# Score products in blocks of one kind, a fox bias in fp32r, the gates in a chain of their own, and new times for the plan's parts

## Chip, cores and metric

The kernel runs on 1 core of one Trainium2 chip. The metric is device time in microseconds from start to end of one execution. Before the change the median of 3 runs is 1596.17 us (1596.13 to 1596.81).

## What is computed

The reference is a stack of transformer parts on 256 tokens of width 1024, batch 1, all in fp32:

- `first_block`, two layers. Each has two SwiGLU FFNs (1024 to 2816 and back) with normed outputs. Between them layer 0 has a gMLP mixer, layer 1 multi-head latent attention (mla): 8 heads, keys of 128 plus 64 rotated columns, values of 128.
- `second_block`, one layer: FFN, a mixing layer, FFN. The mixing layer projects the normed input with `w_in` and has two attentions of 8 heads of 64 columns, each gated and projected, their sum projected again.

The two attentions and mla are causal and go over blocks of 128 queries. Block 0 has 128 keys, block 1 has 256. Cut to the scores:

```python
# mla
sc = q_nope @ k_nope.T + q_rope @ k_rope.T
# forgetting attention (fox); cum = cumsum(log_sigmoid(ff + b_forget))
logits = q @ k.T * scale + cum[:, :, start:end, None] - cum[:, :, None, :end]
# sparse attention (dsa): the 64 best keys by an index score, with a bias by distance
score  = sum_h w[t, h] * relu(q_idx[t, h] @ k_idx[s])
logits = q @ k_sel.T * scale + rel_bias[bucket]
```

## The kernel before

**Weights.** Each weight matrix is cut into units of up to 1024 columns. SyncE loads a unit into a ring of 5 `w_raw` buffers. ScalarE rounds it to fp32r as `w_hi` (line 1277 with a gain, 1269 without), VectorE takes the remainder as `w_lo` (line 1513 or 1508), both in rings of 10. TensorE multiplies each unit with both 128-token blocks in three fp32r products, hi by hi, hi by lo and lo by hi (`product3`, lines 982 to 984). SyncE's load of unit j waits until `w_lo` of unit j-5 is made.

**Plan.** The order of all work on all engines is written out ahead by the class `Plan`. It walks through the units in the order of TensorE and keeps a clock for each engine. Everything that is no unit is a cue of a chain. A cue has parts, each an engine and a duration in the table `PARTS`, and a part is put into its engine's order once the plan's clocks say that its input is ready. A chain belongs to token block 0 or 1, or to neither (the number 2). Before the last unit of a group for block b the plan calls `finish(b)`: it lets its TensorE clock pass, with no unit put in, until all chains of that block are through. Chains of the number 2 are not waited for there. On the chip nothing of the plan's clocks is left. Each engine works through its list and waits on semaphores, TensorE too. Two PSUM banks (`tbank`) take transposes, three pairs of banks take products. `TURNS` names the part after which a transpose's bank is free.

**Attention.** A group is (stage, block b, g): four heads. It has four cues.

- `att0`: scores on TensorE (`att_scores`), then VectorE adds the mask and takes the maximum (lines 1753 to 1769)
- `att1`: ScalarE's exponential (line 1402), VectorE's division by the sum (lines 1776, 1778)
- `att2`: transposes (line 972) and their copies out of PSUM (lines 1784, 1410)
- `att3`: the product with the values (line 1201), then the hi and lo parts of the output (lines 1284, 1522)

In `att_scores` the heads go in pairs: the first products of two heads, their second products, then the same for the other two. The tiles and array rows of the products:

| stage | first product | second product |
|---|---|---|
| mla | line 1154, fp32, 128 rows | line 1164, fp32, 64 rows |
| fox | line 1156, fp32, 64 rows | line 1167, fp32, 8 rows: a column of the unit matrix by `ncumT`, the negated running sum |
| dsa | line 1159, fp32, 64 rows | line 1171, fp32, 128 rows: the flipped unit matrix by the bias rows |

The two heads of a pair use the upper and the lower 64 rows where a product has 64. The index products of dsa (`index`, line 1221) have one product a head, over 64 rows, all four in a row. An fp32 matmul counts twice in the profile, an fp32r one once.

**Gates of fox.** The first group of the mixing layer (`iq_small`, `dk`, `ikT`) also brings the forget gates: `lf1` (VectorE, ScalarE's Exp), `lf2` (VectorE, ScalarE's Ln), `lf3` (VectorE, six small instructions), in one chain that belongs to its block. `cum` (lines 1228, 1230) is the running sum over tokens on TensorE, `cumT` its transpose, which VectorE negates into `ncumT`, [8, 256] (line 1856). After that first group TensorE goes on with the units of fk, fq, fv, dq, then the gate and branch units.

Of the kernel before, what the change touches and what calls it, by code (L numbers as in the profile page):

```python
# [8 lines left out]
F32 = mybir.dt.float32  # L9
F32R = mybir.dt.float32r  # L10
# [5 lines left out]
P = 128  # L16
# [93 lines left out]
def matmuls(columns, n):  # L110
# [4 lines left out]

PARTS = {
# [3 lines left out]
    "post": [("ACT", 1.55), ("DVE", 0.2), ("POOL", 0.8, "side"), ("DVE", 1.5)], "h_add": [("DVE", 1.5)],  # L120
# [12 lines left out]
    "att3": ([("PE", 0.9), ("ACT", 0.6), ("DVE", 0.69)], [("PE", 1.75), ("ACT", 0.6), ("DVE", 0.69)]),  # L133
    "iq_small": [("ACT", 0.69), ("DVE", 0.9), ("ACT", 0.45), ("DVE", 0.2), ("POOL", 0.8)],
    "dk": [("DVE", 0.5), ("PE", 0.44), ("ACT", 0.6)], "ikT": [("PE", 0.22), ("ACT", 0.56)], "lf1": [("DVE", 0.5), ("ACT", 1.6)],
    "lf2": [("DVE", 0.2), ("ACT", 1.6)], "lf3": [("DVE", 1.3)],
    "index": ([("PE", 0.9), ("ACT", 0.6)], [("PE", 0.96), ("ACT", 1.05)]), "index_sum": ([("DVE", 1.4)], [("DVE", 1.9)]),
    "top": ([("DVE", 0.6)], [("DVE", 0.9)]), "sel": [("DVE", 0.7)], "cum": [("PE", 0.3), ("DVE", 0.15)],
    "cumT": [("PE", 0.15), ("DVE", 0.3)], "head_square": [("ACT", 0.69), ("DVE", 0.85), ("POOL", 2.3)],
    "head_norm": [("DVE", 1.4)], "head_turn": [("PE", 0.44), ("ACT", 0.6)], "fv": [("ACT", 0.69)], "gate": [("ACT", 1.4)],  # L140
# [4 lines left out]
         "dk": 2, "ikT": 1, "cumT": 1, "head_turn": 1, "mT": 2}  # L145
# [48 lines left out]
class Plan:  # L194
# [312 lines left out]
def build(nc, d, out):  # L507
    ctx = ExitStack()
    with ctx:
# [83 lines left out]
        with ExitStack() as scope:  # L593
# [7 lines left out]
            ncumT = sb("x_ncumT", [8, TOK], F32, scope)  # L601
# [255 lines left out]
        for b in range(NB):  # L857
            plan.chain(2, plan.seen("lf3", b), ("cum", b), ("cumT", b))
# [9 lines left out]
        def first_items(b):  # L868
            return [("iq_small", b), ("dk", b), ("ikT", b), ("lf1", b), ("lf2", b), ("lf3", b)]
# [94 lines left out]
        def pe_program(e):  # L964
# [163 lines left out]
            def att_scores(stage, b, g, slot):  # L1128
# [20 lines left out]
                for c in range(2):  # L1149
                    two = [s[:, score_slot(2 * c + r), :] for r in range(2)]  # L1150
                    for r in range(2):
                        h_, rr = 4 * g + 2 * c + r, slice(64 * r, 64 * r + 64)
                        if stage == "mla":
                            e.matmul(two[r], qT[:, h_, cols(b)], kT[:, h_, 0:nk], start=True, stop=False, skip_group_check=True)  # L1154
                        elif stage == "fox":
                            e.matmul(two[r], fqT[rr, 2 * g + c, cols(b)], fkT[rr, 2 * g + c, 0:nk], start=True, stop=False,  # L1156
                                     skip_group_check=True)
                        else:
                            e.matmul(two[r], dqT[rr, 2 * g + c, cols(b)], dkT[rr, 0:nk], start=True, stop=False,  # L1159
                                     skip_group_check=True)  # L1160
                    for r in range(2):
                        h_, rr = 4 * g + 2 * c + r, slice(64 * r, 64 * r + 64)
                        if stage == "mla":
                            ins = e.matmul(two[r], qrT[rr, 2 * g + c, cols(b)], krT[rr, 0:nk], start=False, stop=True,  # L1164
                                           skip_group_check=True)
                        elif stage == "fox":
                            ins = e.matmul(two[r], ident[0:8, h_:h_ + 1].broadcast_to([8, P]), ncumT[:, 0:nk], start=False,  # L1167
                                           stop=True, skip_group_check=True)
                        else:
                            at = (2 * c + r + 1) * TOK  # L1170
                            ins = e.matmul(two[r], flip, (bias1, bias2)[g][:, at - nk:at], start=False, stop=True,  # L1171
                                           skip_group_check=True)
# [84 lines left out]
        def act_program(e):  # L1257
# [196 lines left out]

            def index(b, q):
# [30 lines left out]
            def mT_part(s, b):  # L1486
# [7 lines left out]
                      "lf1": lf1, "lf2": lf2, "index": index, "head_square": head_square, "head_turn": head_turn, "fv": fv_part,  # L1494
# [7 lines left out]
        def dve_program(e):  # L1502
# [290 lines left out]
            def iq_small(b):  # L1793
# [4 lines left out]
                if b == 0:  # L1798
# [10 lines left out]
                                       op1=ALU.add).then_inc(pairs.sem(event), 1)  # L1809

# [280 lines left out]
```

## Time and profile before

| | us |
|---|---|
| median of 3 runs | 1596.17 |
| the profiled execution | 1595.55 |
| its span, first to last instruction | 1593.7 |
| TensorE busy, matmuls | 1575.1 |
| VectorE busy | 962.6 |
| ScalarE busy | 810.1 |
| GpSimd busy | 61.9 |

The span is shorter than the execution's time by what lies before the first and after the last instruction. A matmul's duration goes from its start to its modelled end, and the next one starts before that end, so matmul durations overlap. Starts do not. Idle time of an engine is shown with what ended it.

### The profile page before, as it was taken

The page shows a single profiled execution, that of the slowest core. Times are in us where ns is not written, and L with a number is a line of the kernel's source. Part 1 is how long each engine was busy: PE and PEld are TensorE (multiplying, and loading weights), DVE is VectorE, ACT ScalarE, POOL GpSimd, SP SyncE. Part 2 cuts the span into 40 slices and gives each one's busy share as a digit, 9 for nine tenths or more (in the row PEclk, how much of TensorE's full clock was granted, in tenths as well). Part 3 has the DMA queues.
Part 4 walks back from the last instruction along what each step waited for, and adds up shares of the span by engine and source line. Part 5 has one row for each costly group of instructions (what it writes and reads, how often), then busy time and mean ns, then how long its engine had stood idle before and what let it go on. Part 6 is the DMA issues. An engine that isn't in the chain of part 4 may idle for free.

```text
span 1593.7 us, 19785 instructions
## 1 busy us (share of the span) xinstructions
PE 1575.1 (99%) x7742; PEld 1301.4 (82%) x7742; DVE 962.6 (60%) x1258; ACT 810.1 (51%) x1075; POOL 61.9 (4%) x87
## 2 busy tenths in 40 slices
PE   7999999999999999999999999999999999999998
PEld 5888888888888888888888888888888777888887
DVE  6665468666463775537676553755558887666542
ACT  5544455356453655436555543644447654455431
POOL 2000011000000100001000000000002100000000
PEclk9999999999999999999999999999999999999999
DMA  8764576456564575545256564655566344565551
GB/s 257 245 198 159 190 233 203 153 185 211 175 204 150 175 241 167 202 150 185 92 185 225 169 201 146 196 187 185 170 180 189 109 132 133 175 208 188 170 170 67
DMA packets 129997, 285.17 MB, mean 179 GB/s; under 512 B 15522, under 2 KB 30112, under 8 KB 129904
## 3 DMA queue, kind: packets, MB, share of 16 engines
q1 hardware_dynamic: 126784, 275.37, 53.4%
q0 software_dynamic: 2640, 7.59, 1.7%
q8 instruction: 62, 1.02, 0.3%
q10 hardware_dynamic: 480, 0.93, 0.2%
q14 instruction: 31, 0.25, 0.1%
HBM read 282.78 MB, written 1.06 MB: 178 GB/s over the span
## 4 chain that ended last, share of the span: by engine, by line
PE 97%; DVE 1%; ACT 1%; DMA 0%; issue 0%; POOL 0%; SPq 0%; DVEq 0%; ACTq 0%
PE ps L982 30%; PE ps L984 30%; PE ps L983 30%; PE ps L972 4%; PE ps L1201 1%; PE ps L1054 0%; DMA w_raw<-in_ffn_w_up 0%; PE ps L1171 0%; PE ps L1167 0%; PE ps L1154 0%; PE ps L1164 0%; PE ps L1159 0%; PE ps L1156 0%; DVE w_lo L1513 0%; PE ps L1221 0%; ACT w_hi L1277 0%
## 5 line engine op out<-in xcount | busy, mean ns | idle before, releaser
L1513 DVE SCALAR_TENSOR_TENSOR w_lo<-w_raw,gcol,w_hi 128x1024 fp32r<-128x1024 f32 (+4 forms) x412 | 448.8, 1121 | 236.2 <-ACT w_hi L1277 235.3
L982 PE MATMUL ps<-w_hi,nT_hi 128*128 128x512 f32 (+2 forms) x1504 | 576.0, 383 | 3.2 <-DVE w_lo L1513 1.7
L984 PE MATMUL ps<-w_hi,nT_lo 128*128 128x512 f32 (+2 forms) x1504 | 563.9, 375 | 0.0
L983 PE MATMUL ps<-w_lo,nT_hi 128*128 128x512 f32 (+2 forms) x1504 | 562.9, 374 | 0.0
L1277 ACT ACTIVATE w_hi<-w_raw,gcol 128x1024 fp32r<-128x1024 f32 (+4 forms) x412 | 406.8, 1018 | 237.6 <-PE ps L984 229.4
L1508 DVE TENSOR_TENSOR w_lo<-w_raw,w_hi 128x1024 fp32r<-128x1024 f32 x172 | 208.7, 1224 | 201.2 <-ACT w_hi L1269 199.9
L982 PEld LDWEIGHTS ps<-w_hi,nT_hi 128*128 128x128 f32 x1504 | 283.7, 189 | 52.5 <-DVE w_lo L1513 3.0
L984 PEld LDWEIGHTS ps<-w_hi,nT_lo 128*128 128x128 f32 x1504 | 283.4, 188 | 51.9
L983 PEld LDWEIGHTS ps<-w_lo,nT_hi 128*128 128x128 f32 x1504 | 284.1, 189 | 46.6
L1269 ACT ACTIVATE w_hi<-w_raw 128x1024 fp32r<-128x1024 f32 x172 | 180.7, 1058 | 205.2 <-PE ps L984 204.5
L982 PE MATMUL ps<-w_hi,f_hT_hi 128*128 128x512 f32 x528 | 209.0, 396 | 0.0
L984 PE MATMUL ps<-w_hi,f_hT_lo 128*128 128x512 f32 x528 | 208.4, 395 | 0.0
L983 PE MATMUL ps<-w_lo,f_hT_hi 128*128 128x512 f32 x528 | 208.2, 394 | 0.0
L984 PEld LDWEIGHTS ps<-w_hi,f_hT_lo 128*128 128x128 f32 x528 | 99.0, 188 | 23.5
L983 PEld LDWEIGHTS ps<-w_lo,f_hT_hi 128*128 128x128 f32 x528 | 99.0, 188 | 23.3
L982 PEld LDWEIGHTS ps<-w_hi,f_hT_hi 128*128 128x128 f32 x528 | 99.0, 188 | 22.9
L1284 ACT ACTIVATE f_hT_hi<-ps 128x512 fp32r<-128x512 f32 (+1 forms) x72 | 40.5, 563 | 74.8 <-PE ps L972 74.8
L1575 DVE SCALAR_TENSOR_TENSOR f_th<-f_th,stat,ps 128x512 f32<-128x512 f32 (+1 forms) x72 | 50.3, 699 | 38.7 <-ACT f_th L1309 38.7
L1309 ACT ACTIVATE f_th<-ps,stat 128x512 f32<-128x512 f32 (+1 forms) x72 | 47.1, 654 | 40.1 <-PE ps L984 36.2
L1522 DVE SCALAR_TENSOR_TENSOR f_hT_lo<-ps,f_hT_hi 128x512 fp32r<-128x512 f32 (+1 forms) x72 | 46.4, 644 | 24.6 <-ACT f_hT_hi L1284 24.0
L1284 ACT ACTIVATE nT_hi<-ps 128x512 fp32r<-128x512 f32 x40 | 23.9, 598 | 61.4 <-PE ps L972 51.6
L1977 POOL TENSOR_TENSOR stat<-stat,half 128x1 f32<-128x1 f32 x20 | 15.4, 772 | 900.5 <-DVE stat L1584 842.4
(285 smaller groups left out, 1040.1 us busy)
## 6 DMA issues: line engine op xcount, KB each, us to landing
w_raw<-in_ffn_w_gate SPq DMA_DIRECT2D x264, 256.0 KB, 3.0
w_raw<-in_ffn_w_up SPq DMA_DIRECT2D x264, 256.0 KB, 3.9
w_raw<-in_ffn_w_down SPq DMA_DIRECT2D x132, 512.0 KB, 4.2
w_raw<-in_w_in SPq DMA_DIRECT2D x36, 512.0 KB, 4.2
w_raw<-in_gmlp_w_in SPq DMA_DIRECT2D x32, 512.0 KB, 5.2
w_raw<-in_gmlp_w_out SPq DMA_DIRECT2D x16, 512.0 KB, 4.1
w_raw<-in_mla_w_o SPq DMA_DIRECT2D x8, 512.0 KB, 3.9
w_raw<-in_w_out SPq DMA_DIRECT2D x8, 512.0 KB, 4.8
```

The source lines that it names most:

```text
L972: ins = e.transpose(bank(i, n * P, P)[0:t.shape[1], :], t, ident[0:t.shape[0], 0:t.shape[0]])
L982: e.matmul(dst, x[0], w[0], start=start, stop=False, skip_group_check=True)
L983: e.matmul(dst, x[0], w[1], start=False, stop=False, skip_group_check=True)
L984: return e.matmul(dst, x[1], w[0], start=False, stop=stop, skip_group_check=True)
L1269: e.activation(w_hi[:, j % SPLIT, 0:a * w], w_raw[:, j % RAW, 0:a * w], ACT.Copy).then_inc(hi_made.sem, hi_made.mark(j))
L1277: ins = e.activation(w_hi[:, j % SPLIT, at], w_raw[:, j % RAW, at], ACT.Copy, scale=gcol[:, row:row + 1])
L1284: e.activation(dst[0][:, kt0:kt0 + n, cols(b)], src, ACT.Copy, scale=scale).then_inc(hi_out.sem, hi_out.mark(event))
L1309: e.activation(th[f][:, b, 0:g.n], G, ACT.Silu, scale=r_(b)).then_inc(tanh_made.sem, tanh_made.mark(("silu", f, s, b)))
L1508: e.tensor_tensor(w_lo[:, j % SPLIT, 0:a * w], w_raw[:, j % RAW, 0:a * w], hi.bitcast(F32), ALU.subtract).then_inc(lo_made.sem, lo_made.ma ...
L1513: ins = e.scalar_tensor_tensor(out=w_lo[:, j % SPLIT, at], in0=w_raw[:, j % RAW, at], scalar=gcol[:, row:row + 1], in1=hi[:, at].bitcast(F ...
L1522: e.scalar_tensor_tensor(out=dst[1][:, kt0:kt0 + n, cols(b)], in0=src, scalar=scale, in1=dst[0][:, kt0:kt0 + n, cols(b)].bitcast(F32), op0 ...
L1575: e.scalar_tensor_tensor(out=th[f][:, b, 0:n], in0=th[f][:, b, 0:n], scalar=r_(b), in1=two[1][:, 0:n], op0=ALU.mult, op1=ALU.mult).then_in ...
```

## The change

1. `PARTS`: new durations for `post`, `ln_affine`, `mix_u`, `ql_out`, `att1`, `iq_small`, `dk`, `index`, `index_sum`, `cumT`, `head_square`, `head_norm`; `att0` and `att3` have them by stage. `cumT` gets a ScalarE part.
2. `lf1`, `lf2`, `lf3` go from the first group's chain to the chain of `cum` and `cumT`, which is of no block and starts when `ikT` is seen.
3. `att_scores`: the first products of all four heads, then the four second ones. Only the first two (one in each bank) start with the flag that clears the bank.
4. Fox's second product is one fp32r matmul over 128 rows. `ncumT` becomes [128, 256] fp32r, all zero but for the rounded part in rows 0 to 7 (ScalarE) and the remainder in rows 32 to 39 (VectorE). `pick` has ones in rows h and 32 + h of column h. Both are filled in `iq_small(0)` on VectorE.

```diff
-    "post": [("ACT", 1.55), ("DVE", 0.2), ("POOL", 0.8, "side"), ("DVE", 1.5)],
+    "post": [("ACT", 1.3), ("DVE", 0.2), ("POOL", 0.8, "side"), ("DVE", 1.5)],
...
-    "ln_affine": [("DVE", 1.4)], "mix": [("PE", 1.8)], "mix_u": [("DVE", 2.8)],
+    "ln_affine": [("DVE", 1.5)], "mix": [("PE", 1.8)], "mix_u": [("DVE", 2.25)],
...
-    "att0": ([("PE", 1.7), ("DVE", 1.9)], [("PE", 1.9), ("DVE", 3.0)]), "att1": ([("ACT", 2.2), ("DVE", 0.9)], [("ACT", 2.8), ("DVE", 1.45)]),
+    "att0 mla": ([("PE", 1.75), ("DVE", 1.65)], [("PE", 2.9), ("DVE", 2.7)]),
+    "att0 fox": ([("PE", 1.15), ("DVE", 2.0)], [("PE", 1.65), ("DVE", 3.0)]),
+    "att0 dsa": ([("PE", 1.55), ("DVE", 1.65)], [("PE", 2.75), ("DVE", 2.7)]),
+    "att1": ([("ACT", 1.75), ("DVE", 0.9)], [("ACT", 2.2), ("DVE", 1.45)]),
...
-    "iq_small": [("ACT", 0.69), ("DVE", 0.9), ("ACT", 0.45), ("DVE", 0.2), ("POOL", 0.8)],
+    "iq_small": [("ACT", 0.69), ("DVE", 1.3), ("ACT", 0.35), ("DVE", 0.2), ("POOL", 0.8)],
...
-            plan.chain(2, plan.seen("lf3", b), ("cum", b), ("cumT", b))
+            plan.chain(2, plan.seen("ikT", b), ("lf1", b), ("lf2", b), ("lf3", b), ("cum", b), ("cumT", b))
...
-            return [("iq_small", b), ("dk", b), ("ikT", b), ("lf1", b), ("lf2", b), ("lf3", b)]
+            return [("iq_small", b), ("dk", b), ("ikT", b)]
...
+                for k in range(4):
...
+                    e.matmul(s[:, score_slot(k), :], q, keys, start=k < 2, stop=False, skip_group_check=True)
+                for k in range(4):
+                    h_, rr = 4 * g + k, slice(64 * (k % 2), 64 * (k % 2) + 64)
+                    if stage == "mla":
+                        q, keys = qrT[rr, h_ // 2, cols(b)], krT[rr, 0:nk]
+                    elif stage == "fox":
+                        q, keys = pick[:, h_:h_ + 1].broadcast_to([P, P]), ncumT[:, 0:nk]
+                    else:
+                        q, keys = flip, (bias1, bias2)[g][:, (k + 1) * TOK - nk:(k + 1) * TOK]
+                    ins = e.matmul(s[:, score_slot(k), :], q, keys, start=False, stop=True, skip_group_check=True)
...
+            def cumT_part(b):
+                event = ("cumT", b)
+                e.wait_ge(turned_out.sem, turned_out.after(event))
+                e.wait_ge(dve_out.sem, dve_out.after("pick"))
+                e.activation(ncumT[0:8, cols(b)], bank(6 + tbank.place(event), 0, P)[0:8, :], ACT.Copy,
+                             scale=-1.0).then_inc(hi_out.sem, hi_out.mark(event))
...
+                if b == 0:
+                    e.tensor_scalar(ncumT[:, :], mask, 0.0, None, ALU.mult)
+                    e.tensor_tensor(pick[:, :], ident[:, 0:8], ident[:, 32:40], ALU.add).then_inc(dve_out.sem, dve_out.mark("pick"))
...
-                e.wait_ge(turned_out.sem, turned_out.after(event))
-                e.tensor_scalar(ncumT[:, cols(b)], bank(6 + tbank.place(event), 0, P)[0:8, :], -1.0, None,
-                                ALU.mult).then_inc(tbank.sem(event), 1)
+                e.wait_ge(hi_out.sem, hi_out.after(event))
+                e.scalar_tensor_tensor(out=ncumT[32:40, cols(b)], in0=bank(6 + tbank.place(event), 0, P)[0:8, :], scalar=-1.0,
+                                       in1=ncumT[0:8, cols(b)].bitcast(F32), op0=ALU.mult,
+                                       op1=ALU.subtract).then_inc(tbank.sem(event), 1)
```

## Rows read from the trace of the kernel before

**Rows 1.** The page: busy time of each engine, and TensorE's granted clock in 40 slices

```profile
PE 1575.1 (99%) x7742; PEld 1301.4 (82%) x7742; DVE 962.6 (60%) x1258; ACT 810.1 (51%) x1075; POOL 61.9 (4%) x87
...
PEclk9999999999999999999999999999999999999999
```

**Rows 2.** The page: the chain that ended last, by engine

```profile
PE 97%; DVE 1%; ACT 1%; DMA 0%; issue 0%; POOL 0%; SPq 0%; DVEq 0%; ACTq 0%
```

**Rows 3.** Waits of TensorE: for whom, us in total, times, longest us

```profile
PE ps L982 <- DVE nT_lo L1522: 1.5, 1, 1.5
PE ps L1228 <- DVE x_lf L1847: 1.2, 1, 1.2
PE ps L972 <- DVE work L1906: 0.8, 1, 0.8
PE ps L982 <- ACT m_kT L1370: 0.7, 1, 0.7
PE ps L1201 <- DVE m_p L1784: 0.6, 1, 0.6
```

**Rows 4.** Windows: stretch, length; busy PE, PEld, DVE, ACT, POOL; clock; DMA

```profile
1230.00:1350.00 120.00, 118.02 (x649) 89.13 (x648) 98.93 (x186) 64.88 (x132) 9.14 (x5) 1.00 0.37 113
```

**Rows 5.** Timeline of TensorE, mla scores: start us, us, what, shape, count

```profile
771.31 0.71 PE L1154 MATMUL ps<-m_kT,m_qT 128*128 128x128 f32 x4
771.95 0.49 PE L1164 MATMUL ps<-krT,m_qrT 64*128 64x128 f32 x4
772.37 1.13 PE L1154 MATMUL ps<-m_kT,m_qT 128*128 128x256 f32 x4
773.43 0.70 PE L1164 MATMUL ps<-krT,m_qrT 64*128 64x256 f32 x4
774.06 1.13 PE L1154 MATMUL ps<-m_kT,m_qT 128*128 128x256 f32 x4
```

**Rows 6.** Timeline of TensorE, index products and what follows them

```profile
1217.72 0.28 PE L983 MATMUL ps<-w_lo,nT_hi 128*128 128x208 f32 x1
1217.83 0.27 PE L984 MATMUL ps<-w_hi,nT_lo 128*128 128x208 f32 x1
1218.04 0.71 PE L1221 MATMUL ps<-x_ikT,x_dqT 64*128 64x128 f32 x8
1218.68 0.50 PE L982 MATMUL ps<-w_hi,nT_hi 128*128 128x512 f32 x1
1219.02 0.39 PE L983 MATMUL ps<-w_lo,nT_hi 128*128 128x512 f32 x1
1219.25 0.40 PE L984 MATMUL ps<-w_hi,nT_lo 128*128 128x512 f32 x1
...
1230.40 1.14 PE L1221 MATMUL ps<-x_ikT,x_dqT 64*128 64x256 f32 x8
1231.46 0.66 PE L972 MATMUL ps<-cst,work 128*128 128x128 f32 x4
```

**Rows 7.** Timeline of TensorE, first and next start of two fox groups

```profile
1255.43 0.49 PE L1156 MATMUL ps<-x_fkT,x_fqT 64*128 64x128 f32 x4
...
1257.55 0.66 PE L972 MATMUL ps<-cst,work 128*128 128x128 f32 x4
...
1263.62 0.70 PE L1156 MATMUL ps<-x_fkT,x_fqT 64*128 64x256 f32 x4
...
1266.99 0.65 PE L972 MATMUL ps<-cst,x_p 128*128 128x128 f32 x4
```

**Rows 8.** Timeline of TensorE, fp32r products of 256 columns

```profile
769.88 0.28 PE L984 MATMUL ps<-w_hi,m_ql_lo 128*128 128x256 f32 x1
770.00 0.28 PE L982 MATMUL ps<-w_hi,m_ql_hi 128*128 128x256 f32 x1
```

**Rows 9.** Timeline of VectorE behind iq_small(0), and at cumT(1)

```profile
1212.41 0.15 DVE L1680 TENSOR_SCALAR stat<-stat 128x1 f32<-128x1 f32 x1 [1.83 <-ACT work L1429]
...
1241.46 0.27 DVE L1856 TENSOR_SCALAR x_ncumT<-ps 8x128 f32<-8x128 f32 x1
```

More of the change, by code:

```diff
@@ L119 @@
     "nT": [("PE", 0.44), ("ACT", 0.55), ("DVE", 0.64)], "measure": [("ACT", 1.2), ("DVE", 0.15), ("POOL", 1.0)],
-    "post": [("ACT", 1.55), ("DVE", 0.2), ("POOL", 0.8, "side"), ("DVE", 1.5)], "h_add": [("DVE", 1.5)],
+    "post": [("ACT", 1.3), ("DVE", 0.2), ("POOL", 0.8, "side"), ("DVE", 1.5)], "h_add": [("DVE", 1.5)],
     "plain_add": [("DVE", 1.5)], "silu": [("ACT", 0.64), ("DVE", 0.7)], "hT": [("PE", 0.44), ("ACT", 0.55), ("DVE", 0.64)],
@@ L134 @@
-    "iq_small": [("ACT", 0.69), ("DVE", 0.9), ("ACT", 0.45), ("DVE", 0.2), ("POOL", 0.8)],
-    "dk": [("DVE", 0.5), ("PE", 0.44), ("ACT", 0.6)], "ikT": [("PE", 0.22), ("ACT", 0.56)], "lf1": [("DVE", 0.5), ("ACT", 1.6)],
+    "att3 mla": ([("PE", 0.9), ("ACT", 0.6), ("DVE", 0.69)], [("PE", 1.75), ("ACT", 0.6), ("DVE", 0.69)]),
+    "att3 fox": ([("PE", 0.65), ("ACT", 0.4), ("DVE", 0.42)], [("PE", 1.1), ("ACT", 0.4), ("DVE", 0.42)]),
+    "att3 dsa": ([("PE", 0.65), ("ACT", 0.4), ("DVE", 0.42)], [("PE", 1.1), ("ACT", 0.4), ("DVE", 0.42)]),
@@ L136 @@
+    "iq_small": [("ACT", 0.69), ("DVE", 1.3), ("ACT", 0.35), ("DVE", 0.2), ("POOL", 0.8)],
+    "dk": [("DVE", 0.8), ("PE", 0.44), ("ACT", 0.6)], "ikT": [("PE", 0.22), ("ACT", 0.56)], "lf1": [("DVE", 0.5), ("ACT", 1.6)],
     "lf2": [("DVE", 0.2), ("ACT", 1.6)], "lf3": [("DVE", 1.3)],
-    "index": ([("PE", 0.9), ("ACT", 0.6)], [("PE", 0.96), ("ACT", 1.05)]), "index_sum": ([("DVE", 1.4)], [("DVE", 1.9)]),
+    "index": ([("PE", 0.7), ("ACT", 0.6)], [("PE", 0.9), ("ACT", 0.95)]), "index_sum": ([("DVE", 1.5)], [("DVE", 2.1)]),
@@ L138 @@
     "top": ([("DVE", 0.6)], [("DVE", 0.9)]), "sel": [("DVE", 0.7)], "cum": [("PE", 0.3), ("DVE", 0.15)],
-    "cumT": [("PE", 0.15), ("DVE", 0.3)], "head_square": [("ACT", 0.69), ("DVE", 0.85), ("POOL", 2.3)],
-    "head_norm": [("DVE", 1.4)], "head_turn": [("PE", 0.44), ("ACT", 0.6)], "fv": [("ACT", 0.69)], "gate": [("ACT", 1.4)],
+    "cumT": [("PE", 0.15), ("ACT", 0.3), ("DVE", 0.3)], "head_square": [("ACT", 0.69), ("DVE", 0.9), ("POOL", 2.0)],
+    "head_norm": [("DVE", 1.5)], "head_turn": [("PE", 0.44), ("ACT", 0.6)], "fv": [("ACT", 0.69)], "gate": [("ACT", 1.4)],
@@ L144 @@
 TURNS = {"gain_cols": 1, "bias_rows": 1, "nT": 2, "hT": 2, "ws_turn": 1, "yT": 2, "cT": 3, "qlT": 2, "qr_turn": 1, "att2": -1,
-         "dk": 2, "ikT": 1, "cumT": 1, "head_turn": 1, "mT": 2}
+         "dk": 2, "ikT": 1, "cumT": 2, "head_turn": 1, "mT": 2}
 HOP = 0.12
@@ L600, in build @@
             cum = sb("x_cum", [P, NB, 8], F32, scope)
-            ncumT = sb("x_ncumT", [8, TOK], F32, scope)
+            ncumT = sb("x_ncumT", [P, TOK], F32R, scope)
+            pick = sb("x_pick", [P, 8], F32R, scope)
             bf = sb("x_bf", [P, 8], F32, scope)
@@ L1148, in att_scores @@
                 s, nk = score_tiles(event, b)
[L1149 to L1172, printed above, removed]
@@ new lines, in att_scores @@
+                for k in range(4):
+                    h_, rr = 4 * g + k, slice(64 * (k % 2), 64 * (k % 2) + 64)
+                    if stage == "mla":
+                        q, keys = qrT[rr, h_ // 2, cols(b)], krT[rr, 0:nk]
+                    elif stage == "fox":
+                        q, keys = pick[:, h_:h_ + 1].broadcast_to([P, P]), ncumT[:, 0:nk]
+                    else:
+                        q, keys = flip, (bias1, bias2)[g][:, (k + 1) * TOK - nk:(k + 1) * TOK]
+                    ins = e.matmul(s[:, score_slot(k), :], q, keys, start=False, stop=True, skip_group_check=True)
@@ L1493, in act_program @@
                       "att1": att_exp, "att2": att_turn, "att3": att_out, "iq_small": (iq_small, dk_square), "dk": iq_part, "ikT": ikT_part,
-                      "lf1": lf1, "lf2": lf2, "index": index, "head_square": head_square, "head_turn": head_turn, "fv": fv_part,
+                      "lf1": lf1, "lf2": lf2, "cumT": cumT_part, "index": index, "head_square": head_square, "head_turn": head_turn, "fv": fv_part,
                       "gate": gate_part, "mT": mT_part}
```

10 lines of the change are left out of this document (6 added, 4 removed).

## The prediction

> **What bounds the kernel now.** I read the page first: TensorE is busy in nearly the whole span, VectorE and ScalarE in little over half of it, and TensorE's granted clock, PEclk, is at its upper level (2.4 GHz) in all 40 slices [rows 1]. A busy TensorE could still hang on others, so the chain that ended last comes next: 97% of it is TensorE [rows 2]. Then the waits of TensorE. Behind the start of the run five are over 0.5 us: 1.5, 1.2, 0.8, 0.7 and 0.6 us, 4.8 us together [rows 3]. So nearly all time is matmuls standing in line, and a matmul made shorter shortens the run unless what follows it then waits. In the stretch from 1230 to 1350 us, where index, fox and dsa attention run beside the head, gate and branch products, VectorE is busy 98.93 of 120 us [rows 4]: that is the engine that could take the place. A matmul's duration in the profile overlaps the next one's, so below I take only the time from one start to the next.
>
> **Why the score products are dear.** In the mla groups of 128 query rows by 256 keys, a pair of heads over 128 rows of the array takes 1.06 us (772.37 to 773.43) and a pair over 64 rows 0.63 (773.43 to 774.06). With 128 keys the pairs take 0.64 (771.31 to 771.95) and 0.42 (to 772.37) [rows 5]. What is switching in this? The index products, four heads over 64 rows in one block, take 0.64 us with 128 keys (1218.04 to 1218.68) and 1.06 with 256 (1230.40 to 1231.46) [rows 6]. Two pairs by themselves would be 2 x 0.42 = 0.84 and 2 x 0.63 = 1.26, so each block of 64 rows costs 0.20 us beyond its streaming, whatever the keys. The 128-row side agrees: its pairs differ by 1.06 - 0.64 = 0.42 for twice the columns, so 0.42 of the shorter one is streaming and 0.22 is fixed. Changing between 64 and 128 rows costs about 0.2 us for each block.
>
> **The change part by part.**
>
> *Order.* A group goes from 64/128/64/128 blocks (two heads each) to one block of each. It saves one block's fixed 0.20 on the 64-row side and one on the 128-row side, 0.40 a group. There are 4 groups in each of mla, dsa and fox (two query blocks, two head halves). Mla and dsa: 8 x 0.40 = 3.2 us. No matmul is added; that two of the four now begin without the start flag is the same instruction.
>
> *Fox's second product.* It was fp32 over 8 rows, it becomes fp32r over 128. A whole group takes 2.12 us (1255.43 to 1257.55) and with 256 keys 3.37 (1263.62 to 1266.99) [rows 7]. After it, the first four products are the index pattern: 0.64 and 1.06 [rows 6]. The four fp32r products of 256 columns cost 0.12 each (769.88 to 770.00) [rows 8], 0.48. Coming out of 64 rows the first costs 0.11 more (1218.68 to 1219.02 is 0.34, the next 0.23) [rows 6]. So 1.06 + 0.48 + 0.11 = 1.65, a saving of 1.72. For 128 columns of fp32r the trace has no row. Bounds: half of the 256 column step, 0.06, and the 208 column step, 0.11 (1217.72 to 1217.83) [rows 6, 8]. I take 0.11, because 208 columns are hardly cheaper than 256 (0.11 against 0.12), so something that does not shrink with the columns sets the step: 0.64 + 0.44 + 0.11 = 1.19, a saving of 0.93; with 0.06 it would be 1.13. If the product were to run like today's fp32, the group would save the 0.40 of the order alone. Two groups of each size: 2 x 1.72 + 2 x 0.93 = 5.3 us (1.6 to 5.7). Above that the work behind a fox group no longer pays for coming out of an 8-row block, at most 0.11 each; I take 0.3 for the four.
>
> The Trainium skill ("TensorE: Matmul & The Clock Gate", Back-to-back issue gap) has an isolated gap of columns/2.4 GHz plus 2.5 ns, by which the 128 column step would be 0.056 us and these two groups would save 0.4 us more in all. The same page (LDWEIGHTS) has the load of 128 columns of weights at 128/1.2 GHz, 0.107 us, which is what the 208 column row shows, so the trace sides with the load.
>
> *cumT.* The transpose is the same. ScalarE now rounds and negates [8 x 128], then VectorE takes the remainder, where VectorE alone took 0.27 us [rows 9]. Two ScalarE instructions are added, each about that 0.27, and a wait between the engines. VectorE's count stays. Behind the waiting VectorE instruction stand weight splits. TensorE has ring room for those, and cumT(1) ended at 1241.73 while the first fox group that needs it starts at 1263.62 [rows 7, 9]: 21.9 us of cover for 0.3 to 0.6 us. Zero; with the cover gone, 0.3 to 0.6 once.
>
> *Filling ncumT and pick.* Two VectorE instructions in iq_small(0), of 128 x 256 and 128 x 8. Nearest row 0.27, so 0.3 to 0.8 together. VectorE stands idle 1.83 us right behind them, waiting for ScalarE [rows 9]. Zero; uncovered it would push dk, ikT and the first index by that much, and TensorE has head units to run there. ScalarE's wait for pick costs nothing: pick is set before 1212.41, and cumT(1) runs at 1241.46 [rows 9].
>
> *The gates.* lf1 to lf3 (nine small VectorE and two ScalarE instructions a block, with a table load ahead of each of those two) leave the chain that belongs to a block and become, with cum and cumT, a chain of their own. Nothing is added. What matters is the plan: it makes its TensorE clock stand still before the last unit of fk until the block's chain is through, lf3 included. The real TensorE does not stand still there, so it comes to cum(1) before lf3 has run: this is the 1.2 us wait on x_lf [rows 3]. In the new chain cum is put after lf3 with no invented pause. I take this wait as gone, -1.2 (bounds 0 and -1.2).
>
> *The new times of the plan.* They reorder all engines' queues, SP's weight loads with them since these follow w_lo, and POOL's small roots; no DMA is added. No row prices that. The other waits of 0.5 us and over come to 3.6 us [rows 3]: they could all go (-3.6), or as many could come (+3.6). Parts of the plan that get shorter bring transposes nearer to their inputs, so I lean to a little new waiting, +0.4. The fox stretch has less TensorE time to cover the same VectorE work: 98.93 us against 120 - 5.6 - 1.6 - 1.2 = 111.6, still 89%, so I charge no more.
>
> *Sum.* -3.2 - 5.3 - 0.3 - 1.2 + 0.4 = -9.6 us. The profiled execution took 1595.55 us (span 1593.7, 1.85 around it): 1585.95. It lies 0.6 under the median of the runs, 1596.17, so the median after is 1586.6.
>
> **Rivals.**
>
> *A. As summed*, 0.68: 1584 to 1590.
>
> *B. The freed time turns into waits*, 0.15. For it: VectorE at 82% of the stretch, and every group is followed by a softmax of VectorE and ScalarE that ends in transposes. Against: those softmaxes start earlier by the same amount, since each waits for the scores. If half of the 8.8 comes back and the gate wait stays: 1596.2 - 4.4 = 1591.8.
>
> *C. The fp32r product is no shorter*, 0.07: the change does less than it says. Fox then saves 1.6 instead of 5.6; with the gate wait gone 1590.6, without 1591.4. Against it: 256 columns of fp32r at 0.12 stand in the same trace [rows 8] beside about 0.42 for one head of 256 columns in fp32 (a pair grows by 0.42 when each of its two heads gets 128 columns more [rows 5]).
>
> *D. Slower: the gates' chain comes late*, 0.03. In a chain of its own nothing pulls the gates forward. Fox's chain begins only once cumT is seen, and the branch products wait for fox. The place is TensorE at the first branch unit. It decides only when cumT slips past the 21.9 us before the first 256-key group [rows 7, 9]; beyond it each us is a us of the run. To end at +3.2 it must slip by 21.9 + 8.8 + 3.2, about 34 us: 1599.4. Nine short instructions have no such length.
>
> The rest, 0.07, is between B and no change: new waits scattered over other stages by the new plan, 1592 to 1596.
>
> **The numbers.** 1586.6 is A's. Below it lies the case that two thirds of the other 3.6 us of waits go too: 1586.6 - 2.4, 1584.2. Above it, as much new waiting as there is today on top of A gives 1590.2, and C's better end 1590.6; with B's lower part that makes 1591.0. 0.2% is 3.2 us, about what a measurement of this kernel can tell from no change: the border of faster is 1593.0. A, C and nearly all of B are below it: faster 0.92. Same 0.05, slower 0.03.
>
> **What would show it.** Right: a mla or dsa group of 256 keys lasts about 3.0 us from its first start to the next work's, a fox group 1.65 and 1.2; fox's second product shows 4 matmuls a group instead of 8 (fp32 counts twice); no wait of L1228 on x_lf; TensorE's busy time falls by about 8 to 9 us; FFN stages keep their lengths. Wrong: fox's products still counted twice or at over 0.2 us a step (C); TensorE's waits behind the start sum to over 6 us (B); waits on x_ncumT or of branch units on x_oa (D); the 0.2 of switching still there once per pair.

## The result, and the profile after

The changed kernel takes 1593.05 us (median of 13 runs, 1591.91 to 1593.97) against 1596.66 us before (13 runs beside them, 1595.31 to 1599.04). The ratio is 0.9975, with a 95% interval of 0.9968 to 0.9983. It is faster, but by 3.6 us where 9.6 were forecast, and the time lies above the top of the range, 1591.0. The profiled execution took 1591.93 us, with a span of 1590.1.

The page after, with the rows that answer to [rows 1] and [rows 2]:

```profile
PE 1569.0 (99%) x7726; PEld 1300.6 (82%) x7726; DVE 962.3 (61%) x1260; ACT 810.3 (51%) x1077; POOL 56.0 (4%) x87
...
PE 97%; ACT 1%; DVE 1%; DMA 0%; issue 0%; SPq 0%; DVEq 0%; ACTq 0%
```

There are 16 matmuls fewer (fox's second product counts once instead of twice, 4 groups of 4), two instructions more on VectorE and on ScalarE each, and the chain is TensorE as before. Busy time fell by 6.1 us, not by 8 to 9. The row of the granted clock (PEclk) is the same 40 nines as in [rows 1]. A slice is 40 us long, and a short fall does not show in it; that will matter.

The waits of TensorE after, as [rows 3] of before (for whom, us in total, times, longest us):

```profile
PE ps L980 <- DVE m_nat L1707: 1.8, 1, 1.8
...
PE ps L990 <- DVE nT_lo L1531: 1.5, 1, 1.5
PE ps L990 <- ACT x_p L1468: 1.4, 1, 1.4
PE ps L990 <- ACT m_kT L1372: 1.2, 1, 1.2
...
PE ps L1203 <- DVE x_p L1766: 0.9, 1, 0.9
PE ps L990 <- DVE work L1916: 0.8, 1, 0.8
PE ps L1203 <- DVE m_p L1793: 0.3, 1, 0.3
```

Read it against [rows 3]: nT_lo (1.5) and work (0.8) stand as they did, m_p fell from 0.6 to 0.3, the wait on x_lf is gone as forecast. But m_kT grew from 0.7 to 1.2, and three are new: 1.8 on m_nat in the mla stage, 1.4 and 0.9 on x_p in the index and fox stretch. That is 7.9 us where there were 4.8.

The score products did what they should. TensorE's timeline after, mla first, then a fox group of 256 keys [rows 5, 7]:

```profile
772.75 1.05 PE L1165 MATMUL ps<-m_kT,m_qT 128*128 128x128 f32 x8
...
774.38 1.99 PE L1165 MATMUL ps<-m_kT,m_qT 128*128 128x256 f32 x8
776.30 1.13 PE L1174 MATMUL ps<-krT,m_qrT 64*128 64x256 f32 x8
777.37 0.39 PE L990 MATMUL ps<-w_hi,m_ql_hi 128*128 128x256 f32 x1
...
1265.28 1.13 PE L1165 MATMUL ps<-x_fkT,x_fqT 64*128 64x256 f32 x8
1266.34 0.73 PE L1174 MATMUL ps<-x_ncumT,x_pick 128*128 128x256 f32 x4
1266.92 0.60 PE L980 MATMUL ps<-cst,x_p 128*128 128x128 f32 x4
```

The mla group of 256 keys takes 777.37 - 774.38 = 2.99 us ("about 3.0"), one of 128 keys 1.63, and the fox group 1266.92 - 1265.28 = 1.64 ("1.65"). Fox's fp32r products of 256 columns step by 0.11 to 0.12 us after a first of 0.22.

**How the two traces are compared below.** Matmuls of the projections have the same order in all kernels, so I align them by their count and take the time between two of them. Two stretches carry nearly everything: mla (121.70 us long before) and index/fox/dsa (182.44 us long before). Within a stretch, steps from one start to the next are added up by kind, and what is idle is counted apart. What lies ahead of the first FFN, where TensorE waits for its first inputs, differs from execution to execution by up to 2.1 us and is left out.

| stretch | before | after | of it scores | waits | other steps |
|---|---|---|---|---|---|
| mla | 121.70 | 123.00 | -1.58 | +2.13 | +0.74 |
| index, fox, dsa | 182.44 | 177.79 | -6.84 | +1.05 | +1.14 |

The scores gained 8.4 us in all, of 8.8 expected. So the question is where 5 us went.

### The profile page after: what moved, and what is told of

Same layout as the page of the kernel before. It is cut to its first block, busy times and chain, and to the rows that moved or that the text cites. A ratio compares the mean times of both kernels' runs of the same rounds, so it can differ in the third digit from the quotient of the medians.

```text
span 1590.1 us, 19759 instructions
## 1 busy us (share of the span) xinstructions
PE 1569.0 (99%) x7726; PEld 1300.6 (82%) x7726; DVE 962.3 (61%) x1260; ACT 810.3 (51%) x1077; POOL 56.0 (4%) x87
## 4 chain that ended last, share of the span: by engine, by line
PE 97%; ACT 1%; DVE 1%; DMA 0%; issue 0%; SPq 0%; DVEq 0%; ACTq 0%
PE ps L990 30%; PE ps L992 30%; PE ps L991 30%; PE ps L980 4%; PE ps L1165 1%; PE ps L1174 1%; PE ps L1203 1%; PE ps L1062 0%; DMA w_raw<-in_ffn_w_up 0%; ACT w_hi L1279 0%; DVE w_lo L1522 0%; PE ps L1223 0%; ACT x_p L1468 0%; DVE stat L1768 0%; ACT L1311 0%
```

## The clock fell for under 4 us

"Other steps" in the second stretch are the first clue: 512-column products cost more there without any wait beside them. Windows of after (stretch, length; busy PE, PEld, DVE, ACT, POOL; granted clock; DMA) and the timeline of TensorE in the same place:

```profile
1280.00:1281.00 1.00, 0.68 (x13) 0.44 (x8) 0.90 (x5) 0.22 (x1) 0.00 (x0) 1.00 0.00 0
1281.00:1282.00 1.00, 0.54 (x2) 0.48 (x3) 0.97 (x2) 1.00 (x7) 0.00 (x0) 0.89 0.02 8
1282.00:1283.00 1.00, 1.00 (x4) 0.80 (x3) 0.96 (x4) 1.00 (x5) 0.00 (x0) 0.50 0.09 16
1283.00:1284.00 1.00, 1.00 (x4) 0.60 (x3) 0.97 (x3) 0.73 (x1) 0.98 (x1) 0.50 0.00 0
```

```profile
1279.57 1.11 PE L1203 MATMUL ps<-x_p,x_fv 128*64 128x128 f32 x16 [0.88 <-DVE x_p L1766]
1281.46 0.56 PE L990 MATMUL ps<-w_hi,nT_hi 128*128 128x512 f32 x1 [0.78 <-DVE work L1916]
1281.81 0.63 PE L991 MATMUL ps<-w_lo,nT_hi 128*128 128x512 f32 x1
...
1283.95 1.05 PE L980 MATMUL ps<-cst,work 128*128 128x128 f32 x4
1284.65 0.72 PE L990 MATMUL ps<-w_hi,nT_hi 128*128 128x512 f32 x1
1285.21 0.39 PE L991 MATMUL ps<-w_lo,nT_hi 128*128 128x512 f32 x1
1285.44 0.40 PE L992 MATMUL ps<-w_hi,nT_lo 128*128 128x512 f32 x1
```

TensorE waited 0.88 us, ran 16 short products in 1.11, waited 0.78, and a third of a microsecond later its granted clock was 0.50: the lower level, 1.2 GHz. From 1281.81 to 1283.95 five products take 0.43 each instead of 0.23 (1285.21 to 1285.44), the four transposes 0.70 instead of 0.35, the product at 1284.65 0.56 instead of 0.32: 1.0 + 0.35 + 0.24 = 1.6 us lost, with TensorE busy all the while, so no view of waits shows it. The Trainium skill ("TensorE: Matmul & The Clock Gate", Back-to-back issue gap) has 512 columns at the lower level at 512/1.2 ns, 427 ns; the trace agrees with 0.43. In the trace of before, the wait of 0.8 on work stands alone there, the clock is 1.00, and behind the start no step of a 512-column product is over 0.40 us (a window of before):

```profile
1281.00:1283.00 2.00, 1.40 (x18) 0.90 (x16) 1.86 (x6) 1.64 (x6) 0.00 (x0) 1.00 0.03 8
```

**A trace shows one execution, and the clock differs between executions.** The mean granted clock of each execution is on record. A fall of 3.4 us to half the clock takes 0.001 off the mean of 1590 us (3.4 x 0.5 / 1590). Of the 41 executions of the kernel before that ran beside the experiments, 14 had a mean of 1.000 and took 1595.4 us on average; 11 had 0.997 and took 1598.5. So the kernel before has falls too, in some executions, at places that no trace here shows, and they cost up to 3 us; its profiled execution has none. The change had 1.000 in 3 of 13, so the fall near 1281 is not in every execution of it. e1_order and e2_products below had 1.000 in all ten, e8_old_post_chain in 4 of 5, and e3_times in 1 of 8, the one that was profiled. This is a likely reason why the differences by stretch, which come from one trace each, and those of the medians disagree below by up to 1.5 us.

## The experiments

The stretches of all kernels, as change against before in us, each from one profiled execution; the time is the median of each kernel's own runs, and the ratio is to the runs of before beside it.

| kernel | mla | index, fox, dsa | time | ratio |
|---|---|---|---|---|
| the change | +1.29 | -4.65 | 1593.05 | 0.9975 [0.9968, 0.9983] |
| e1_order | -1.43 | -3.13 | 1590.81 | 0.9960 [0.9948, 0.9973] |
| e2_products | -1.45 | -4.61 | 1589.45 | 0.9952 [0.9938, 0.9966] |
| e3_times | +2.78 | +0.01 | 1601.39 | 1.0024 [1.0014, 1.0034] |
| e4_gates | -0.03 | +0.51 | 1596.83 | 1.0000 [0.9991, 1.0009] |
| e5_old_times | -1.42 | -5.76 | 1588.23 | 0.9947 [0.9934, 0.9959] |
| e6_old_chain | +1.33 | -7.20 | 1591.50 | 0.9968 [0.9955, 0.9980] |
| e7_old_post | -1.46 | -4.63 | 1588.86 | 0.9952 [0.9940, 0.9965] |
| e8_old_post_chain | -1.45 | -7.19 | 1586.81 | 0.9937 [0.9925, 0.9950] |
| e9_fp32_rows128 | -1.49 | -3.85 | 1590.66 | one run |
| e10_fp32r_rows8 | -1.48 | -6.67 | 1589.26 | one run |
| e11_low_chain | -1.50 | +3.45 | 1597.68 | 1.0006 [0.9997, 1.0016] |

### Each part alone on the kernel before

**e1_order**: the kernel before with four first products in one block, then four second ones; everything else, fp32 over 8 rows for fox too, as it was.

```diff
+                for k in range(4):
+                    ...
+                    e.matmul(s[:, score_slot(k), :], q, keys, start=k < 2, stop=False, skip_group_check=True)
+                for k in range(4):
+                    ...
+                        q, keys = ident[0:8, h_:h_ + 1].broadcast_to([8, P]), ncumT[:, 0:nk]
```

> The kernel before with the score products in blocks of one kind, and nothing else: fox keeps its fp32 product over 8 rows, the plan and so every engine's order stay as they were. Theory P (the new times of the plan lost the gain): the full switching time comes back, 12 groups x 0.40 = 4.8 us, and TensorE's five waits stay within 0.5 us of their 4.8 us sum: ratio 0.9970, some 1591.8. Theory S (a shorter score product leaves its softmax uncovered, so waits grow by what the products shrink): the waits grow by 2 us and more, ratio 0.998 or above.

Measured: the scores save 1.58 in mla and 3.15 in the second stretch, 4.73 together or 0.39 a group, and the waits stay to the hundredth (2.71 and 2.09 us in the two stretches, 2.70 and 2.09 before). So shorter scores alone do not expose the softmax. The term of the sum holds: what a group does less often now is to change the number of rows. The Trainium skill ("TensorEngine Tiling (Array Packing)", Key Properties) says that changing the tiling mode drains TensorE. The trace is in line with that, at 0.2 us for a block; no run parts a drain from another cost of the change of rows.

**e2_products**: e1_order with fox's bias as fp32r over 128 rows (fill, pick, cumT in two parts), still with the old times, but for cumT's new ScalarE part, and the old gates chain.

```diff
-                        q, keys = ident[0:8, h_:h_ + 1].broadcast_to([8, P]), ncumT[:, 0:nk]
+                        q, keys = pick[:, h_:h_ + 1].broadcast_to([P, P]), ncumT[:, 0:nk]
```

> The changed kernel's products in full (blocks, fp32r fox bias, cumT over ScalarE), but with the old times in the plan and the gates back in their block's chain. P: score groups shrink by 8.4 us as in the changed kernel, waits stay near 4.8 us: ratio 0.9947, some 1588. S: the waits grow by 3 us and more, ratio 0.997 or above, about the changed kernel's 0.9975.

Measured: scores -7.28 in the second stretch, so the bias product is worth 7.28 - 3.15 = 4.13 us (4.0 in the sum). But here waits come back, +2.17, most of it in one that is new:

```profile
PE ps L990 <- ACT x_gate_a L1492: 1.6, 1, 1.6
...
PE ps L980 <- DVE work L1919: 1.0, 1, 1.0
```

So with the plan's old times rival B is partly true: of 7.28 us, 2.67 are lost again.

**e3_times**: the kernel before with the new plan times only.

```diff
-    "post": [("ACT", 1.55), ("DVE", 0.2), ("POOL", 0.8, "side"), ("DVE", 1.5)], "h_add": [("DVE", 1.5)],
+    "post": [("ACT", 1.3), ("DVE", 0.2), ("POOL", 0.8, "side"), ("DVE", 1.5)], "h_add": [("DVE", 1.5)],
...
```

> The kernel before with the new times of the plan alone. P: it is slower than before by what the change lost, 2 to 5 us (ratio 1.0015 to 1.003), with the waits that the changed kernel has at 742 us (1.2 us, on m_kT) and 756 us (1.8 us, on m_nat). S: no change, 0.9995 to 1.0005, and the wait at 756 us is not there. The new times are too short for the old fox products here (1.15 and 1.65 against 2.12 and 3.37 us), which may add waits of its own in fox.

Measured: slower, 1.0024. Behind the start the two traces differ by 3.2 us: 2.78 in mla, with the same waits of 1.8 and 1.2 that the change has (waits +2.13 as there, other steps +0.65), and 0.4 in the FFN stages. The medians differ by 4.3; the profiled execution is the fastest of the eight, and the only one with a mean clock of 1.000.

```profile
PE ps L977 <- DVE m_nat L1703: 1.8, 1, 1.8
...
PE ps L987 <- ACT m_kT L1375: 1.2, 1, 1.2
```

So the loss in mla comes with the plan's times alone, without any new product.

**e4_gates**: the kernel before with the gates in their own chain only.

```diff
-            plan.chain(2, plan.seen("lf3", b), ("cum", b), ("cumT", b))
+            plan.chain(2, plan.seen("ikT", b), ("lf1", b), ("lf2", b), ("lf3", b), ("cum", b), ("cumT", b))
-            return [("iq_small", b), ("dk", b), ("ikT", b), ("lf1", b), ("lf2", b), ("lf3", b)]
+            return [("iq_small", b), ("dk", b), ("ikT", b)]
```

> The kernel before with the gates in a chain of their own, old times. Theory G (the gates' chain puts the Ln with its table load ahead of the index Relu on ScalarE, so a pair of banks comes free late): the wait of L1228 on x_lf (1.2 us) goes and one of about 1.4 us on x_p's Relu comes near 1240 us: ratio 1.0000, within 0.5 us. Theory of the prediction (the wait goes and nothing comes): 0.9993, 1.2 us less.

Measured: no difference, 1.0000. The wait of 1.2 on x_lf is gone, and one on x_gate_a stands 80 us later:

```profile
PE ps L982 <- ACT x_gate_a L1483: 1.6, 1, 1.6
```

I had expected a wait on the index Relu near 1240; in this kernel there is none. In this order of the queues another small operation is the late one, and the 1.2 us of the sum do not show in the time.

### One part of the change undone

**e5_old_times** and **e6_old_chain**: the change with all of the old plan times (but for cumT's ScalarE part), and the change with the gates back in the blocks' chain (e4's lines reversed).

> The changed kernel with all old times in the plan (cumT keeps its ScalarE part); gates in their own chain. Theory P (new times lost the gain): the mla stage loses its waits of 1.2 and 1.8 us and comes back to 0.65, 0.56 and 1.49, some 2.9 us less than the changed kernel there; the fox and dsa stage keeps the gates' part. Median near 1589.5, ratio 0.9955. Theory S (short products expose the softmax): stays at 0.9975. Measured so far: products alone 0.9952, times alone 1.0024.

> The changed kernel with the gates back in their block's chain, new times kept. Theory G (the gates' chain brings a wait of about its own gain): the wait of 1.4 us on x_p's Relu near 1241 us goes, the one of L1230 on x_lf (1.2 us) comes back; the mla stage is as in the changed kernel to 0.1 us. Ratio within 0.0005 of 0.9975, some 1593. If the gates' chain and not the times had cost the gain, it comes down by 2 us or more, to 0.996.

Measured: the old times give mla back in full (-1.42, as in e1_order) and the kernel runs in 1588.23. The old chain leaves mla as it is in the change (+1.33) and gives 7.20 instead of 4.65 in the second stretch, 2.55 more. So two causes stand apart by stretch: times in mla, the gates' chain behind the index.

How does the chain of the gates bring a wait of 1.4 us on the index Relu (L1468)? ScalarE and TensorE, in the change:

```profile
1240.18 1.28 ACT L1455 ACT_TABLE_LOAD   x1
1241.47 0.21 ACT L1455 ACTIVATE x_lf<-x_lt 128x8 f32<-128x8 f32 x1
1241.59 1.01 ACT L1468 ACTIVATE x_p<-ps 128x1024 f32<-128x1024 f32 x1
...
1240.13 1.14 PE L1223 MATMUL ps<-x_ikT,x_dqT 64*128 64x256 f32 x8
1242.65 0.50 PE L990 MATMUL ps<-w_hi,nT_hi 128*128 128x512 f32 x1 [1.38 <-ACT x_p L1468]
```

and in e8_old_post_chain, which has the old chain:

```profile
1234.12 1.28 ACT L1455 ACT_TABLE_LOAD   x1
...
1235.53 1.01 ACT L1468 ACTIVATE x_p<-ps 128x1024 f32<-128x1024 f32 x1
...
1231.54 1.13 PE L1223 MATMUL ps<-x_ikT,x_dqT 64*128 64x256 f32 x8
1232.61 0.50 PE L990 MATMUL ps<-w_hi,nT_hi 128*128 128x512 f32 x1
```

The gates' table load stands ahead of this Relu in both, so it is not the cause. With the old chain the Relu comes 2.9 us after its product has ended (1232.67), and TensorE does not wait, because the product behind it, of fq, has another pair of banks. In the change the Relu comes only 0.3 us after its product has ended (1241.27). But there the plan has put this index product behind the products of fq for block 0 and right before those for block 1, and has given both the same pair. So these wait for the Relu, whenever it runs: 0.3 us of the 1.38 are ScalarE's delay, and the other 1.1 the Relu itself. Why the plan puts the index product there once the gates run beside it was not followed further.

With the old chain the waits of the stretch are 0.8 on x_dkT and 1.2 on x_lf, 2.11 in all against 3.14. The other 1.5 us are, in these traces, the low clock: the two waits of 0.9 and 0.8 near 1280 are not there with the old chain, and neither is the fall (e7_old_post, with the new chain, has both: waits of 0.87 and 0.77 near 1278, and a granted clock of 0.50 from 1280 to 1283). Nothing in the sum had a place for that.

**e7_old_post**: the change with one number of the plan set back.

```diff
-    "post": [("ACT", 1.3), ("DVE", 0.2), ("POOL", 0.8, "side"), ("DVE", 1.5)], "h_add": [("DVE", 1.5)],
+    "post": [("ACT", 1.55), ("DVE", 0.2), ("POOL", 0.8, "side"), ("DVE", 1.5)], "h_add": [("DVE", 1.5)],
```

> The changed kernel with one duration set back: post, ScalarE 1.3 to 1.55 us. By the plan's order this alone puts the transposes of the mla input, ql_out and kT back where they were. Theory P1 (this one number cost the mla stage): the waits at 742 and 756 us go back to 0.65 and 0, the stage is 2.9 us shorter, the rest unchanged within 0.5: ratio 0.9957, some 1590.2. If other times did it: 0.9975 as before.

Measured: mla is back at -1.46, and two drifts of 0.2 us in FFN stages that the change, e3_times and e6_old_chain have are gone with it: 2.75 + 0.4 = 3.2 us from this one entry in the traces, 4.2 by the medians. What it moves is seen on VectorE. After, ahead of the new wait at 755.87:

```profile
754.07 1.95 DVE L1522 SCALAR_TENSOR_TENSOR w_lo<-w_raw,gcol,w_hi 128x768 fp32r<-128x768 f32 x2 [2.90 <-ACT w_hi L1279]
...
757.36 0.29 DVE L1707 TENSOR_TENSOR m_nat<-m_nat 128x128 f32<-128x128 f32 x1
```

and before:

```profile
751.03 1.02 DVE L1513 SCALAR_TENSOR_TENSOR w_lo<-w_raw,gcol,w_hi 128x768 fp32r<-128x768 f32 x1 [0.34 <-ACT w_hi L1277]
752.90 0.15 DVE L1682 TENSOR_SCALAR stat<-stat 128x1 f32<-128x1 f32 x1 [0.85 <-ACT work L1379]
...
754.35 0.29 DVE L1698 TENSOR_TENSOR m_nat<-m_nat 128x128 f32<-128x128 f32 x1
754.56 1.01 DVE L1513 SCALAR_TENSOR_TENSOR w_lo<-w_raw,gcol,w_hi 128x768 fp32r<-128x768 f32 x1
```

In both the rotation's six operations take about 1.6 us. Before, they run between two weight splits and are through at 754.6. After, two splits stand in front of them, these wait 2.90 us for ScalarE, and the rotation that TensorE's transposes need ends at 757.65. A split can come late, TensorE has others in store; the rotation can't. VectorE runs them in the order of its list, so 2.90 us of idle time on an engine that is busy for 61% of the span became 1.8 us of TensorE.

**e8_old_post_chain**: both undone, the old `post` and the old gates chain, on the change.

> Both: post at 1.55 and the gates in their block's chain, the other new times kept. P1 and G together: the mla stage as in e7, no wait on x_p's Relu, the one on x_lf back: ratio 0.9957 within 0.0006. If the new times of fox and dsa alone are good, it beats the products with all old times (0.9952).

Measured: 1586.81 us (1585.59 to 1587.34), 0.9937 of before, below the change by 6.2 us of medians, -1.45 and -7.19 by stretch. The two causes add up: 1.29 + 1.45 = 2.74 in mla, 7.19 - 4.65 = 2.54 in the second stretch, 0.4 of drifts, 5.7 us together. Its four executions with a mean clock of 1.000 took 1586.7 us on average, 8.8 less than those of before: the shorter scores in full, and next to nothing besides. Waits of TensorE in the second stretch:

```profile
PE ps L1230 <- DVE x_lf L1859: 1.2, 1, 1.2
PE ps L1223 <- ACT x_dkT L1447: 0.8, 1, 0.8
```

This is the fastest of all, faster than both kernels. Beside e2_products, which has the same products and chain and all of the old times, its second stretch is 2.58 us shorter: with the new products, the other new times (the attention parts by stage among them) are worth having. The old ones brought e2_products the wait on x_gate_a.

### Rows or type

**e9_fp32_rows128** and **e10_fp32r_rows8**, both on e8_old_post_chain, part the two things that the change did to fox's bias: x_ncumT and x_pick in fp32; or the product over rows 0 to 7 alone. The second leaves out the remainder rows of the cumulated gates. Each has one execution, so the steps of the products are the evidence here, and not the time.

```diff
-            ncumT = sb("x_ncumT", [P, TOK], F32R, scope)
-            pick = sb("x_pick", [P, 8], F32R, scope)
+            ncumT = sb("x_ncumT", [P, TOK], F32, scope)
+            pick = sb("x_pick", [P, 8], F32, scope)
```

```diff
-                        q, keys = pick[:, h_:h_ + 1].broadcast_to([P, P]), ncumT[:, 0:nk]
+                        q, keys = pick[0:8, h_:h_ + 1].broadcast_to([8, P]), ncumT[0:8, 0:nk]
```

> This is e8_old_post_chain with x_ncumT and x_pick kept in fp32: fox's second product stands over 128 rows as in the change, but in fp32. It parts the two things that the change did to that product: the rows (8 to 128) and the type (fp32 to fp32r). Theory T (the type brings the gain): fp32 runs as two records of about 0.22 us per 256 columns and 0.11 per 128, so a fox group of 256 keys lasts 1.64 - 0.57 + 8 x 0.22 + 0.1 = about 2.9 us instead of 1.64, one of 128 keys 1.14 - 0.50 + 8 x 0.11 = about 1.5 instead of 1.14; two groups of each size: about 3.3 us slower than e8_old_post_chain, span near 1588.4. Theory R (the switch of rows brings the gain): groups stay within 0.3 us of 1.64 and 1.14, span near 1585.7. Waits should be those of e8_old_post_chain, 0.84 and 1.15 in the index stretch among them, as the plan is the same.

> This is e8_old_post_chain with fox's second product over rows 0 to 7 alone, in fp32r: it leaves out the remainder of the cumulated gates, so the bias has fp32r's precision only. It parts rows from type from the other side. Theory T (the type brings the gain): the product stays at four records of 0.11 us, group 1.64 and 1.14 us, the span within 0.5 us of e8_old_post_chain's 1585.1. Theory R: going between 64 rows, 8 rows and the 128 rows of the work behind costs 0.1 us more at each border, at most 0.2 a group, so about 0.4 to 0.8 us slower in all; if the row count sets the time of a load or a pass, groups of 128 keys get shorter instead, to about 0.9 us.

Timeline of TensorE, the first fox group of 256 keys, e9_fp32_rows128, then e10_fp32r_rows8:

```profile
1264.32 1.13 PE L1165 MATMUL ps<-x_fkT,x_fqT 64*128 64x256 f32 x8
1265.38 1.99 PE L1174 MATMUL ps<-x_ncumT,x_pick 128*128 128x256 f32 x8
1267.21 0.60 PE L980 MATMUL ps<-cst,x_p 128*128 128x128 f32 x4
```

```profile
1265.39 1.13 PE L1165 MATMUL ps<-x_fkT,x_fqT 64*128 64x256 f32 x8
1266.45 0.73 PE L1174 MATMUL ps<-x_ncumT,x_pick 8*128 8x256 f32 x4
1267.11 0.66 PE L980 MATMUL ps<-cst,x_p 128*128 128x128 f32 x4
```

Measured: in fp32 the group takes 2.89 us and shows 8 records instead of 4; the stretch is 3.34 us longer (3.3 expected). Over 8 rows it takes 1.72 instead of 1.64, and the stretch is 0.52 us longer. So of the bias product's 4.1 us the type brings 3.3 and more, and the rows 0.5 to 0.7 (e9_fp32_rows128's scores save 3.86 in this stretch, e1_order's 3.15).

### The gates' chain once more

**e11_low_chain**: e8_old_post_chain with the gates in their own chain, marked low.

```diff
+            plan.chain(2, plan.seen("ikT", b), ("lf1", b), ("lf2", b), ("lf3", b), ("cum", b), ("cumT", b), low=True)
```

> This is e8_old_post_chain with the gates in their own chain, as in the change, but with that chain marked low, so the plan lets it run less far ahead of its engines (0.8 us instead of 1.6 to 4.0). With the chain not low (e7_old_post) the stretch from the index on lost 2.6 us against e8_old_post_chain: the index Relu queued behind the gates' Ln with its table load on ScalarE (TensorE waited 1.38 us for the pair of banks). Theory Q (a queue matter: the gates get ahead of the index work on ScalarE and VectorE): marked low they no longer push in, both the 1.38 wait and the old 1.15 on x_lf go, and the time is 1 to 3 us below e8_old_post_chain, near 1585. Rival N (each order of these small instructions gives a wait of its own): one wait of 1 to 2 us goes and another comes, and the time lies between e8_old_post_chain (1586.8) and e7_old_post (1588.9).

Both theories missed, and Q also took the gates' table load for the cause of the 1.38 us, which the two traces above do not bear out. The time is 1597.68 us, as before the change:

```profile
PE ps L1165 <- DVE x_ncumT L1868: 7.5, 1, 7.5
```

This is the mechanism of rival D, at the first fox group instead of the first branch unit: a chain that yields to everything comes late, and TensorE waits for x_ncumT. The clock fell within the wait, and stayed low behind it (windows of e11_low_chain):

```profile
1257.00:1263.00 6.00, 0.09 (x2) 0.12 (x2) 5.41 (x19) 0.12 (x1) 0.00 (x0) 0.72 0.08 32
1263.00:1264.00 1.00, 1.00 (x8) 0.83 (x8) 0.00 (x0) 0.09 (x1) 0.00 (x0) 0.50 0.00 0
```

## Why the prediction was wrong

- **Order**: right. 4.8 us in the sum, 4.73 in e1_order, with every wait left where it was.
- **Fox's second product**: right. 4.0 us without the order's share, 4.13 measured. Of the two bounds for 128 columns of fp32r, the 0.11 of the 208 column row held: the steps in the changed kernel are 0.11, after a first of 0.16, and the group takes 1.14 us (1.19 in the sum). e9 and e10 show that the type brings most of it.
- **cumT, filling, pick**: right, no wait on x_ncumT or x_pick in the change, and none of ScalarE's at pick that reached TensorE. That the cover matters was seen in e11_low_chain.
- **The gates** (-1.2 us): failed in this kernel. The wait on x_lf went, but I took the chain for free because "nothing is added". The step lacked its other half: the order that the plan then writes for everything beside the gates, and which banks each product takes in it. With the change's products and times the own chain costs 2.55 us net (e6_old_chain against the change, e8_old_post_chain against e7_old_post 2.56), of which 1.0 is more waiting and 1.5 the fallen clock. With the old times it gained 1.15 (e5_old_times against e2_products), as summed; with the old products too it lost 0.5. A term of one sign was taken for an edit whose sign depends on the rest of the order.
- **The new times of the plan** (+0.4 us): failed, by size and by what it was made of. `post` alone cost 3.2 us. With the gates' own chain, as in the change, all of the new times together cost 4.0 us behind the start (the change against e5_old_times: 2.71 in mla, 1.11 in the second stretch, the rest in FFN stages), which is above the bound of +3.6. With the old chain they cost 0.6 (e6_old_chain against e2_products), since the second stretch gains 2.6 there. I took a value near the middle of the bounds for want of a row. A row was there to weigh: [rows 3] already had a wait on m_kT in mla, that is, a stage where inputs are just in time, and `post` is placed in front of it.
- **The two together**: they were summed at -0.8 and measure +3.1 (the change against e2_products: 2.74 in mla, -0.04 in the second stretch, 0.4 in FFN stages). That is most of the miss. The rest is in e2_products itself: its scores save 8.9 us, and 2.2 come back as waits and 0.6 in other steps, where the sum had nothing.
- **Rivals**: B, freed time turned into waits (1591.8, range top 1591.0), came nearest in time, and its sign came too, waits of over 6 us (7.9). But its cause did not bring the waits of the change: e1_order has shorter scores and no new wait, and e8_old_post_chain has all of the change's products and waits no longer than before. They come from the order, as in the last case of the rivals, "new waits by the new plan" (1592 to 1596), to which I gave a share of 0.07. C is refuted by e2_products; its second figure, 1591.4, leaves out the +0.4 of the new times and should be 1591.8. D happened only where I brought it about.
- **Signs**: the groups' lengths, the count of fox's second product and the wait on x_lf came as said. Busy time fell by 6.1 us and not by 8 to 9, with 1.6 us of the difference from the fallen clock, and the FFN stages did not keep their lengths, by 0.4 us.
- **The stretch of VectorE**: I charged nothing for VectorE at 89%, and e8_old_post_chain bears this out. In e2_products 2.2 us of waits came by the same shortening under the old times, so whether it passes depends on the order, and the spare 11% did not ensure it.

What stays open: which of the two waits, or the short products between them, makes the clock fall near 1281 (in the trace of before, one wait of 0.8 in the same place does not), and what makes it fall in other executions, of before too; no run parts these. Nor was it tried why the second index product moves with the gates' chain, or which of the other new times is worth the 2.58 us between e2_products and e8_old_post_chain.

## What to carry to other kernels

Where a planner's durations order the queues, changing one is changing the program: a duration closer to the trace can put a short operation that TensorE needs behind a long one that could wait, so change such entries one at a time and price each by a run, apart from the change of the work. Sum up what else moves in the queues with a chain, and which banks the products then take, not only the wait that it removes. And when two traces differ by more than their waits, look at the granted clock in windows of a microsecond: 40 slices hide a fall that costs as much as a wait. Look at the mean clock of every execution too: the one that was profiled may be the one without a fall.

## What the hardware showed that I had not expected

- Two waits of under a microsecond (0.88 and 0.78) were followed by the lower clock for 3.4 us, at a loss of 1.6 us, so the waits show half of what is lost at this place. In the same trace, waits of 1.8 and 1.5 that stood alone, in mla, left the clock at 1.00.
- Executions of one kernel differ in this: 11 of 41 of the kernel before had a mean granted clock of 0.997 and took 3.1 us longer than the 14 with 1.000.
- fp32 costs as much over 8 rows as over 128: the fox group takes 2.89 us in e9_fp32_rows128, and 3.37 of [rows 7] less 0.40 for the order is 2.97. And in the change the block of four fp32r products takes 0.50 us with 128 keys (1257.34 to 1257.84) and 0.58 with 256 (1266.34 to 1266.92), so half the columns save 0.02 a product. The Trainium skill ("TensorE: Matmul & The Clock Gate", LDWEIGHTS) has the load of 128 columns at 128/1.2 ns, 107 ns, and the trace agrees with 0.11 as the shortest step of these products.
